# Moving the tiles of a weight ring to 16 and 48 bytes past a multiple of 64

### What is the reference?

```python
x = layer_norm(x, emb_ln_g, emb_ln_b)
proj = x @ w_in[l]
u_pool, q, c, iq, ik, iw = jnp.split(proj, SPLIT_POINTS, axis=-1)
...
o_lat = dsa_sparse_attention(q_lat, c, iq, ik, iw, rel_bias)
...
mix = jnp.concatenate([pool_out, attn_out], axis=-1) @ w_o[l]
x = layer_norm(ALPHA * x + mix, ln1_g[l], ln1_b[l])
ff = jnp.square(jax.nn.relu(x @ w_up[l])) @ w_down[l]
x = layer_norm(ALPHA * x + ff, ln2_g[l], ln2_b[l])
```

### What was edited?

The four tiles of the rounded halves get 16 more elements (64 bytes) per partition, and the kernel uses a part of each: `whi` begins 4 elements (16 bytes) into its tile, `wlo` 12 elements (48 bytes). The sizes stay multiples of 64 bytes, so every tile behind them is at the same offset from a multiple of 64 as before. `whi[1]` is also used as a tile of attention values (`v_tiles`), and moves there too. `LINE` is 64, `D` 1024, `P` 128.

```diff
         rows = sb("rows", [P, CB, D])
         wring = [sb(f"wring{s}", [P, D]) for s in range(4)]
-        whi = [sb(f"whi{s}", [P, D], F32R) for s in range(2)]
-        wlo = [sb(f"wlo{s}", [P, D], F32R) for s in range(2)]
+        quarter = LINE // 16
+        whi = [sb(f"whi{s}", [P, D + 4 * quarter], F32R)[:, quarter:quarter + D] for s in range(2)]
+        wlo = [sb(f"wlo{s}", [P, D + 4 * quarter], F32R)[:, 3 * quarter:3 * quarter + D] for s in range(2)]
         score = sb("score", [P, CB, S])
```

### What did one profiled run look like?

How to read it: one execution, slowest core, us unless ns; L and a number is a source line. 1 busy time by engine, 2 the same in 40 slices (tenths; PEclk the granted TensorE clock), 3 DMA queues, 4 the chain that set the end, 5 groups by cost and what they waited for, 6 DMA issues and landing times.

```text
span 1194.5 us, 16206 instructions
## 1 busy us (share of the span) xinstructions
PE 1157.1 (97%) x5517; PEld 949.9 (80%) x5517; DVE 828.2 (69%) x1270; ACT 547.4 (46%) x890; POOL 524.0 (44%) x418
## 2 busy tenths in 40 slices
PE   5998999999999999999999999999999999999997
PEld 4786777678888888888788778978888888888886
DVE  6389987878768888888988788878433333332357
ACT  5646644875274244343343366661443433433540
POOL 1237875855356876876875743231003004004002
PEclk9999999999999999999999999999999999999999
DMA  8824531013124243342343200044323333433331
GB/s 235 263 69 133 159 82 59 2 68 102 43 75 137 88 133 97 91 138 88 98 130 99 94 1 1 1 162 121 106 89 102 110 104 90 119 92 91 121 106 70
DMA packets 126852, 118.62 MB, mean 99 GB/s; under 512 B 5773, under 2 KB 99530, under 8 KB 126794
## 3 DMA queue, kind: packets, MB, share of 16 engines
q1 hardware_dynamic: 126794, 117.86, 32.3%
HBM read 107.34 MB, written 10.50 MB: 99 GB/s over the span
## 4 chain that ended last, share of the span: by engine, by line
PE 77%; POOL 8%; DVE 8%; issue 4%; ACT 2%; DMA 1%; POOLq 0%; DVEq 0%; ACTq 0%; SPq 0%
PE g_bank L1767 14%; PE g_bank L1769 14%; PE g_bank L1768 14%; PE wide L1767 9%; PE wide L1769 9%; PE wide L1768 9%; POOL wlo L479 3%; PE g_bank L1942 3%; POOL rows L900 3%; PE g_bank L1713 2%; PE wide L1890 1%; DVE score L1030 1%; DVE win L653 1%; DVE logit L1104 1%; PE wide L1834 1%
## 5 line engine op out<-in xcount | busy, mean ns | idle before, releaser
L479 POOL TENSOR_TENSOR wlo<-wring,whi 128x1024 fp32r<-128x1024 f32 x93 | 228.9, 2461 | 176.3 <-ACT whi L1613 110.2
L1767 PE MATMUL g_bank<-xhi,whi 128*128 128x512 f32 (+1 forms) x736 | 283.1, 385 | 2.8 <-DVE xlo L719 1.6
L1613 ACT ACTIVATE whi<-wring 128x1024 fp32r<-128x1024 f32 x120 | 127.3, 1061 | 342.4 <-PE wide L1769 174.2
L1768 PE MATMUL g_bank<-xlo,whi 128*128 128x512 f32 (+1 forms) x736 | 279.8, 380 | 0.0
L1769 PE MATMUL g_bank<-xhi,wlo 128*128 128x512 f32 (+1 forms) x736 | 279.7, 380 | 0.0
L479 DVE TENSOR_TENSOR wlo<-wring,whi 128x1024 fp32r<-128x1024 f32 x65 | 80.4, 1236 | 188.4 <-ACT whi L1613 187.2
L1767 PE MATMUL wide<-whi,hhi 128*128 128x512 f32 x480 | 187.3, 390 | 0.8 <-POOL wlo L479 0.4
L1768 PE MATMUL wide<-wlo,hhi 128*128 128x512 f32 x480 | 186.8, 389 | 0.0
L1769 PE MATMUL wide<-whi,hlo 128*128 128x512 f32 x480 | 186.8, 389 | 0.0
L1767 PEld LDWEIGHTS g_bank<-xhi,whi 128*128 128x128 f32 x736 | 138.3, 188 | 34.5 <-issue 5.7
L1769 PEld LDWEIGHTS g_bank<-xhi,wlo 128*128 128x128 f32 x736 | 138.3, 188 | 26.6
(11 more groups left out here) (267 smaller groups left out, 1964.4 us busy)
## 6 DMA issues: line engine op xcount, KB each, us to landing
wring<-in_w_up SPq DMA_DIRECT2D x64, 512.0 KB, 4.1
wring<-in_w_down SPq DMA_DIRECT2D x64, 512.0 KB, 3.7
wring<-in_w_in SPq DMA_DIRECT2D x26, 512.0 KB, 4.3
wring<-in_w_o SPq DMA_DIRECT2D x16, 512.0 KB, 4.9
rows<-in_x SPq DMA_DIRECT2D x8, 512.0 KB, 5.2
normalized_rows<-rows SPq DMA_DIRECT2D x8, 512.0 KB, 5.8
rows<-normalized_rows SPq DMA_DIRECT2D x4, 512.0 KB, 5.3
emb_stage<-normalized_rows SPq DMA_DIRECT2D x4, 512.0 KB, 4.7
```

Of the source, the lines that this page charges most:

```text
L479: eng.tensor_tensor(parts_of(name, lo_tile(name)), parts_of(name, wring[n % 4]), parts_of(name, hi_tile(name)).bitcast(F32), ALU.subtract) ...
L1613: nc.scalar.activation(whi[(R[("mlp", c, 0)] + j) % 2][:, :], wring[(first + j + 2) % 4][:, :], ACT.Copy)\
L1767: nc.tensor.matmul(out_ap, w_hi, m_hi, start=first, stop=False)
L1768: nc.tensor.matmul(out_ap, w_hi, m_lo, start=False, stop=False)
```

### What were the times without the change?

| what | value |
|---|---|
| time, median of 2 | 1196.07 us (1195.94 to 1196.19) |
| profiled execution | time 1196.28 us, span 1194.5 us |
| granted TensorE clock, mean | 0.999 |
| PE (TensorE products) | 1157.1 us busy, 97% |
| PEld (its weight loads) | 949.9 us busy, 80% |
| DVE (VectorE) | 828.2 us busy, 69% |
| ACT (ScalarE) | 547.4 us busy, 46% |
| POOL (GpSimd) | 524.0 us busy, 44% |
| chain that ended last | PE 77%, POOL 8%, DVE 8%, issue 4% |

### Faster or slower?

Change in run time: +1.3%.

The kernel takes 1211.77 us (1211.42 to 1212.12, 2 runs) where it took 1196.07: 1.0131 times as long, interval 1.0088 to 1.0175. The profiled execution has a span of 1209.6 us, 15.1 more than before. TensorE's busy time grew from 1157.1 to 1173.8 us, its idle time in the span shrank from 37.4 to 35.8 us: the engine doesn't wait longer, the same 5517 products take longer.

What follows compares the result with a forecast made beforehand. The prediction took TensorE to bound the kernel where the change acts. It gave the makers of the halves nothing and TensorE's reading 2 us: 1196 + 2 = 1198 us, 8 times in 10 between 1193 and 1218 us.

Steps and rivals of the forecast that it cites:

- TensorE bounds the kernel where the change acts: Feed-forward stage: TensorE busy for all of 300.00 us with 1325 products, one every 226.4 ns.
- The makers of the halves cost nothing: Ring units of 5.43 us: rounding and subtraction take 3.52 us together, 1.9 us spare; this side was given nothing.
- TensorE's own reading, priced at 2 us: Products reading a shifted ring tile: nothing, or a nanosecond or two over 3648 products, 3.6 to 7.3 us; 2 us added.
- the likeliest case, within 2%: Whole kernel: time changes by no more than 2% either way, chance 0.80.
- The rival, one more piece of 64 bytes per shifted operand: TensorE's shifted reads: 33 pieces instead of 32, 7.1 ns for 3648 products, 26 us, 1222 us; slower by over 2%: 0.15.
- The sentence that nothing in the rows points to a collision: Faster by 2% needs TensorE's distance to fall 6.6 ns over 3648 products; no row shows a collision the shift would remove.

Runs made afterwards that it cites:

- the first such control: Against the kernel before: the four ring halves in tiles 64 bytes larger, beginning 64 bytes in, at multiples of 64; 1210.17 us, ratio 1.0115.

### Why was the prediction right in its range and low in its middle?

**The cause.** The kernel became 15.7 us slower (1196.07 to 1211.77 us) because TensorE's products of 512 columns with an operand in the moved ring tiles follow one another at a larger distance: from 227.1 to 231.2 ns on average where the ring half is the held operand, from 226.8 to 232.9 ns where it streams in the products with w_down. Nothing waits longer; TensorE's idle time went from 37.4 to 35.8 us.

The edit begins the halves at 16 and 48 bytes past a multiple of 64, and its larger tiles push one another, so that the four halves lie 16, 80, 176 and 240 bytes from where they were. The runs show that two separate conditions keep the spacing of the products at 227 ns, and the change breaks both.
- Each operand begins at a multiple of 64 bytes. With the working arena (the tiles of the other operand) set 16 bytes off, products that take both operands from it, at an unchanged distance from each other, went from 226.9 to 232.2 ns from start to start.
- The tile that TensorE holds as weights and the tile that streams lie a suitable distance apart in memory. With the ring alone moved by 256 bytes the time stayed at 1196.29 us (ratio 1.0000, 0.9991 to 1.0010); moved alone by 128 bytes it rose to 1213.26 us (1.0137, 1.0120 to 1.0154), with every start a multiple of 64; with ring and arena moved together by 64 or 128 bytes it stayed (0.9998 and 0.9997). The tiles behind the ring moved by 256 bytes in the change too; they did so in the run at 1196.29 us as well and cost nothing.

The two don't add: with the 16 and 48 bytes alone and no half pushed by 64 the kernel took 1211.49 us, with starts at multiples of 64 in tiles that each push the next by 64 bytes 1210.17 us, and with both, as in the change, 1211.77 us. With the 16 and 48 bytes alone, both the start and the distance are off, so how that loss, and that of the change, splits between the two conditions is open.

**TensorE bounds the kernel where the change acts: right.** It was busy for 97% of the span before and after, and the time moved with the spacing.

**The makers of the halves cost nothing: right.** The prediction gave the rounding and the subtraction 1.9 us to spare per unit of 24 products and expected no change from shifted addresses. ScalarE's rounding went from 1061 to 1059 ns, GpSimd's subtraction from 2461 to 2479. VectorE's mean rose from 1236 to 1284 ns, but its median stayed at 1226, so some instances were held up, not all; TensorE's waits for the low halves were 1.6 us before and 1.0 us after.

**TensorE's own reading, priced at 2 us: this step failed in its size.** The prediction named the right place, TensorE's reading of a shifted operand, and priced it at a nanosecond or two for each of 3648 products (3.6 to 7.3 us), weighed down to 2 us against the chance of no cost at all. Measured are 4.1 ns on the products with a ring half as weights, 6.1 on those with w_down and 4.3 on those with w_o, about 18 us, of which 15.1 reach the span. (192 of the 3648 have 256 columns and lost nothing; 192 with w_o, which the count left out, lost in their place.) The step also took the change for a move of four starts to 16 or 48 past a multiple of 64 and nothing more; the distance between the operands, which costs as much by itself, is not in the prediction. The middle, 1198 us, was 14 us low. The range of 1193 to 1218 us held the result, and so did the likeliest case, within 2%; but the upper side of the range leans on the rival below, not on the 2 us of the sum, so that it held is in part luck.

**The rival, one more piece of 64 bytes per shifted operand (7.1 ns, 1222 us): near in size, wrong as told.** It makes a start off 64 the only condition, and the ring moved by 128 bytes loses as much with every start on a multiple of 64. It also charges every product alike. After the change, in the second feed-forward stage, the mean over a unit of w_up is 232.2 or 229.9 ns and over one of w_down 232.7 or 233.6, depending on which of the two tiles of each half the unit uses, and inside a unit of w_down single distances run from 227 to 237 ns. The change cost 15.7 us and no run more than 17.1 (working arena 16 bytes off: 1213.85 us where the kernel before took 1196.77 on that chip), not 26.

**The sentence that nothing in the rows points to a collision: true of the rows, and misleading.** The sentence looked for a collision that the shift would remove. The kernel before had none of this cost (its distances repeat as 226, 227, 227 ns, unit after unit), and rows of a good arrangement can't show that a move brings one in.

The Trainium skill's "SBUF — State Buffer", section "SBUF: two separate sides", says that TensorE never waits on another engine for the memory. The traces agree nearly: with VectorE, ScalarE and GpSimd all idle the products that stream xlo (the low half of the tokens) against a held ring half were 229.6 ns apart after the change, with all three busy 230.7; with the ring alone moved by 128 bytes it was 232.3 and 232.2 ns. So the loss is there without the other engines. "TensorE: Matmul & The Clock Gate", section "Step-by-step: what each phase is for", of the Trainium skill says that loading the next weights takes no read bandwidth from the running product. The runs differ from what one would conclude: where the two operands lie relative to each other changed the spacing from 227 to 232.6 ns. That the two reads of TensorE collide in the memory is the natural reading of a cost that goes by their distance, but no run saw the collision itself; it is argued, not shown. Nor do the runs tell which read of weights it would be. In the kernel before, those of the next product are loaded while one streams:

```profile
1000.05 0.39 PE L1768 MATMUL wide<-wlo,hhi 128*128 128x512 f32 x1
1000.05 0.19 PEld L1769 LDWEIGHTS wide<-whi,hlo 128*128 128x128 f32 x1
```

### What carries over to other kernels?

Where TensorE runs without a gap, place both operands of its fp32r products of 512 columns at multiples of 64 bytes and a multiple of 256 bytes from each other, as in the arrangements of this kernel that kept 227 ns, and mind that padding one tile moves all those behind it. Judge it by the distance from start to start, or by how many products fit in a stretch, not by the duration of one. A test of a placement needs a control that moves the same tiles by an amount that is thought harmless: here the first such control, at multiples of 64, kept the loss, and it turned the explanation round.

### What did the runs show of the hardware?

- fp32r products of 512 columns, each with its own weights, start every 226.7 ns at full granted clock when well placed (544 cycles of 2.4 GHz), and every 228.6 to 234.8 ns when not (means over units of 24 products in the feed-forward stages of the seven kernels that lost). With 256 columns the change costs nothing: 119.4 ns before, 117.9 after.
- Distance between the held and the streaming operand: with moves of the whole ring, 0 and 256 bytes are good (1196.07 and 1196.29 us) and 128 bad (1213.26 us). With the halves moved by 64, 128, 192 and 256 bytes, the streamed low half at 192 bytes gives 229.9 ns and the one at 256 bytes 226.6. A move of the whole ring by 64 was not tried.
- Start of both operands 16 bytes past a multiple of 64, at an unchanged distance: 232.2 ns instead of 226.9. Starts 32 or 48 bytes past one were not tried by themselves.
- Moves of 16 and 48 bytes in the outputs and inputs of ScalarE's rounding (1061 to 1059 ns) and of VectorE's subtraction (median 1226 ns in both) cost nothing.
